# Token rows of experts 2 to 8 fetched by an indirect transfer in place of a product with the table

## What was changed

The normed tokens are stored once to device memory (`xh_rows`, 256 rows of 4 KB) by SyncE, after the first 11 units of the first expert have been issued. For each of experts 2 to 8, two matmuls of `G` with a column of token numbers (`ramp`) give the token of each slot; VectorE turns these into integers (`slot_token`); GpSimd issues an indirect transfer of 96 rows into `rows_`; and TensorE turns the rows with eight transposes into the same banks as before. The first expert keeps `gather`.

```diff
+        ramp = sb("ramp", [P, TT])
+        slot_token = sb("slot_token", [P, 1], I32)
+        rows_ = take(D)
+        xh_rows = nc.dram_tensor("xh_rows", (T, D), F32, kind="Internal").ap()
...
                     expert_unit(gw, dw, i)
+                if ps_no == 0:
+                    need(sp, xh_ready, 1, 8)
+                    for tt in range(TT):
+                        sp.dma_start(xh_rows[tt * P:(tt + 1) * P, :], xh[:, tt, :]).then_inc(rows_stored, 16)
...
+            def slot_tokens(v):
+                pe.wait_ge(g_ready.sem, v + 1)
+                pe.wait_ge(ramp_ready.sem, 1)
+                for tt in range(TT):
+                    ins = mm(ps[0:CAP, 7, 256:257], G[:, tt, :], ramp[:, tt:tt + 1], start=(tt == 0), stop=(tt == TT - 1))
+                ins.then_inc(slot_full.sem, 1)
+
+            def turn_rows(v):
+                pe.wait_ge(rows_fetched, 16 * v)
+                for r in range(2):
+                    for i in range(4):
+                        k = 4 * r + i
+                        ins = pe.transpose(ps[:, r, i * CAP:(i + 1) * CAP], rows_[0:CAP, k * P:(k + 1) * P], ident[0:CAP, 0:CAP])
+                    ins.then_inc(gat_full.sem, 1)
...
                     pe.wait_ge(gt_ready.sem, ve + 2)
+                    if ps_no == 0 and not last:
+                        slot_tokens(e)
                     down(v, 0, quad_rows(0))
 
                     gate_up(v, 2, (0, 1))
+                    if ps_no == 0 and not last:
+                        pe.wait_ge(slot_ready.sem, e)
                     turn(v, 1)
...
                     turn(v, 2)
-                    if not last:
+                    if ps_no == 0 and not last:
+                        turn_rows(e)
+                    elif not last:
                         gather(ve + 1)
                     down(v, 1, quad_rows(1)[4:])
...
+            do(pool.iota(ramp[:], pattern=[[P, TT]], base=0, channel_multiplier=1, allow_small_or_imprecise_dtypes=True), ramp_ready)
...
+            pool.wait_ge(rows_stored, 16 * TT)
+            for e in range(1, NE):
+                pool.wait_ge(slot_ready.sem, e)
+                if e > 1:
+                    pool.wait_ge(gat_full.sem, 2 * e)
+                pool.indirect_dma_start(out=rows_[0:CAP, :], out_offset=None, in_=xh_rows,
+                                        in_offset=bass.IndirectOffsetOnAxis(ap=slot_token[0:CAP, 0:1], axis=0)) \
+                    .then_inc(rows_fetched, 16)
...
                     choose(e - first + 1, g_ready)
+                    if ps_no == 0 and e < first + NE - 1:
+                        dve.wait_ge(slot_full.sem, e)
+                        if e > 1:
+                            dve.wait_ge(rows_fetched, 16 * (e - 1))
+                        dve.tensor_copy(slot_token[0:CAP, :], ps[0:CAP, 7, 256:257]).then_inc(slot_ready.sem, 1)
```

More of the change, by code:

```diff
@@ L423, in trunk @@
         router_s = flag("router_s", 2)
+        rows_stored = ctx.enter_context(nc.semaphore("rows_stored"))
+        rows_fetched = ctx.enter_context(nc.semaphore("rows_fetched"))
+        ramp_ready = flag("ramp_ready", 1)
+        slot_full = flag("slot_full", NE - 1)
+        slot_ready = flag("slot_ready", NE - 1)
         router_d = flag("router_d", 2)
```

## The program it belongs to

```python
def moe_swiglu(h, router_w, router_b, w_gate, w_up, w_down):
    tokens = h.reshape(-1, dm)                       # 256 x 1024, normed
    logits = tokens @ router_w + router_b
    top_logit, top_idx = lax.top_k(logits, TOP_K)    # 2 of 8
    gates = jax.nn.softmax(top_logit, axis=-1)
    ...                                              # slots of each expert: slot_tok, slot_gate
    xs = tokens[slot_tok].reshape(n_blocks, MOE_BLOCK, dm)

    def expert_block(args):
        xb, e = args
        return (jax.nn.silu(xb @ w_gate[e]) * (xb @ w_up[e])) @ w_down[e]

    ys = lax.map(expert_block, (xs, block_exp)).reshape(cap, dm)
    ys = ys * slot_gate[:, None]
    return jax.ops.segment_sum(ys, slot_tok, num_segments=n_tok)
```

## Baseline

| | before |
|---|---|
| median of 3 runs (lowest, highest) | 1505.9 us (1505.44, 1507.41) |
| profiled execution's own time | 1508.38 us |
| its span | 1506.7 us |
| TensorE busy, share of the span | 1419.7 us, 94% |
| VectorE / ScalarE / GpSimd busy | 445.7 / 187.0 / 159.7 us |
| mean granted TensorE clock | 0.979 of full |
| moved by DMA, mean | 349.18 MB, 232 GB/s |
| TensorE's share of the chain that ended last | 79% |

### One profiled run, no edit

How to read it: one execution, slowest core, us unless ns; L and a number is a source line. 1 busy time by engine, 2 the same in 40 slices (tenths; PEclk the granted TensorE clock), 3 DMA queues, 4 the chain that set the end, 5 groups by cost and what they waited for, 6 DMA issues and landing times.

```text
span 1506.7 us, 28763 instructions
## 1 busy us (share of the span) xinstructions
PE 1419.7 (94%) x12594; PEld 792.7 (53%) x12594; DVE 445.7 (30%) x849; ACT 187.0 (12%) x410; POOL 159.7 (11%) x232
## 2 busy tenths in 40 slices
PE   7878889999999998879899999999999999999998
PEld 6757764444444875765445345453453544535444
DVE  6998764000001388683210100200102001010010
ACT  2222221000001041321010000000000000000000
POOL 3432245000000215220000000000000000000000
PEclk9989999999999999999799999999999999999999
DMA  7311012544443331002399999999999999999996
GB/s 269 121 47 57 29 43 98 179 148 146 152 154 140 114 113 57 29 28 84 115 350 387 353 385 337 364 383 347 383 349 344 392 351 367 354 357 397 344 363 243
DMA packets 95730, 349.18 MB, mean 232 GB/s; under 512 B 10864, under 2 KB 10864, under 8 KB 95600
## 3 DMA queue, kind: packets, MB, share of 16 engines
q1 hardware_dynamic: 95600, 347.29, 62.2%
HBM read 346.20 MB, written 1.05 MB: 230 GB/s over the span
## 4 chain that ended last, share of the span: by engine, by line
PE 79%; DVE 17%; issue 2%; POOL 1%; ACT 1%; DMA 1%; DVEq 0%; SPq 0%; ACTq 0%; POOLq 0%
PE ps L1159 30%; PE ps L1197 15%; PE ps L1042 9%; PE ps L1065 5%; PE ps L737 3%; PE ps L1130 2%; PE ps L996 2%; PE ps L1118 2%; DVE arena L2010 1%; PE ps L1174 1%; DVE arena L1992 1%; PE ps L1026 1%; DVE arena L1993 1%; DVE arena L1889 1%; PE ps L884 1%
## 5 line engine op out<-in xcount | busy, mean ns | idle before, releaser
L1159 PE MATMUL ps<-ring,arena 128*32 128x512 f32 (+1 forms) x4608 | 463.7, 557 | 1.0 <-DVE arena L2226 0.7
L1159 PEld LDWEIGHTS ps<-ring,arena 128*32 128x32 f32 x4608 | 149.4, 110 | 299.2 <-issue 293.3
L1197 PE MATMUL ps<-ring,arena 128*32 128x256 f32 x4224 | 232.5, 379 | 0.0
L1197 PEld LDWEIGHTS ps<-ring,arena 128*32 128x32 f32 x4224 | 136.6, 110 | 91.8 <-issue 4.8
L2213 DVE TENSOR_TENSOR arena<-arena,ps 128x256 f32<-128x256 f32 (+1 forms) x72 | 27.8, 398 | 525.6 <-ACT arena L1537 525.6
L1042 PE MATMUL ps<-ring,arena 128*128 128x512 f32 x320 | 140.8, 593 | 2.8 <-DVE arena L2049 2.8
L737 PE MATMUL ps<-arena,ring 128*128 128x256 f32 x512 | 115.3, 385 | 0.0
L737 PEld LDWEIGHTS ps<-arena,ring 128*128 128x128 f32 x512 | 98.0, 193 | 17.5 <-issue 3.1
L1042 PEld LDWEIGHTS ps<-ring,arena 128*128 128x128 f32 x320 | 59.9, 190 | 75.2 <-issue 75.2
L1065 PE MATMUL ps<-ring,arena 128*128 128x512 f32 x176 | 77.2, 592 | 0.0
L2049 DVE TENSOR_TENSOR arena<-arena,ps 128x256 f32<-128x256 f32 x22 | 8.3, 417 | 202.1 <-ACT arena L1519 202.1
(11 more groups left out here) (368 smaller groups left out, 1242.2 us busy)
## 6 DMA issues: line engine op xcount, KB each, us to landing
ring<-in_gu_moe SPq DMA_DIRECT2D x352, 512.0 KB, 6.7
ring<-in_d_moe SPq DMA_DIRECT2D x176, 512.0 KB, 7.2
ring<-in_mix_w SPq DMA_DIRECT2D x60, 516.0 KB, 4.4
ring<-in_gu_dense SPq DMA_DIRECT2D x44, 512.0 KB, 3.5
ring<-in_d_dense SPq DMA_DIRECT2D x22, 512.0 KB, 3.5
sw<-in_small_w SPq DMA_DIRECT2D x2, 928.0 KB, 10.1
x<-in_x SPq DMA_DIRECT2D x2, 512.0 KB, 4.7
out_x<-x SPq DMA_DIRECT2D x4, 256.0 KB, 3.2
```

Source lines behind the costliest of these rows:

```text
L1159: ins = mm(o, xgT[:, k, cols(g)], m, start=(k == 0), stop=(k == KT - 1))
L1197: ins = mm(ps[cols(j), 4 + g, 0:256], stationary(q, u, g), w[:, 256 * j:256 * j + 256], start=(u == 0), stop=(u == D_UNITS - 1))
```

## A guess before measuring

TensorE's queue was taken to bound the expert stage, as long as the weights keep up: 1505.9 - 15.4 (gathers replaced) + 1 (given back to the weights) = 1491.5 us, range 1487 to 1502.

## Timing with the edit

The kernel needs nearly the same time, 0.44% less.

| | before | after |
|---|---|---|
| median of 6 runs (lowest, highest) | 1506.45 us (1505.44, 1507.41) | 1499.59 us (1497.08, 1502.64) |
| ratio, 95% interval | | 0.9956 [0.9943, 0.9968] |
| profiled execution, its span | 1508.38, 1506.7 us | 1502.64, 1500.7 us |
| first gather of the expert stage starts | 727.3 us | 729.9 us |
| from there to the end of the span | 779.4 us | 770.8 us |

The kernel became faster by 6.9 us, about half of the 14.4 us forecast. In the profiled execution the changed half of the span is 8.6 us shorter. The half before it is 2.6 us longer there. Of the change only two things stand in it, one small GpSimd instruction at its start and the store of the tokens, issued at 717.4 and landed at 721.3 us; the 2.6 us are there already at 707 us, ahead of the store.

A forecast was written before the change was run, and what follows sets the result against it.

The forecast's parts named there:

- TensorE has no gaps in the expert stage: Expert stage: matmuls stand end to end, so whatever leaves TensorE's queue shortens the stage if the weights keep up.
- The gathers' 3.8 us for each of seven experts: Expert stage: 3.81 us gathers become 1.1 us of transposes and 0.5 us of slot-number matmuls; 15.4 us saved in all.
- The rows have 30 us to arrive: Each expert's fetch: slot numbers known near 878 us, rows wanted at 909 us, so the fetch is off the path.
- I give back 1 us in all: Expert stage: shorter by 2.2 us and 0.39 MB longer per expert, weights come closer to setting the pace; 1 us lost.
- the prediction's own price of 0.95 us: DMA engines: 0.39 MB of fetched rows at 415 GB/s, in a stretch where they already run full.
- The strongest way to the other side: Fetch through few DMA engines, at worst one for 15 us: seven experts lose 7 us each, 1540 us; slower 0.09.
- The store of 1 MB at the start of the stage: Start of the expert stage: the store falls where the ring is full; no time was added for it.

## Looking back

### Why the direction was right and the size wrong

The forecast was 1491.5 us, 14.4 us faster; measured were 1499.59 us against 1506.45 us, 6.9 us faster. The main cause of that outcome: the shorter TensorE work was worth 16.6 us, and 9.1 of them were lost again because the fetch of each expert's rows takes the DMA engines just ahead of a stretch in which the weights land only 0.4 to 1.6 us before their use, so that TensorE waits for them. With one fetch in place of seven the loss was 1.4 us and the kernel took 1491.86 us; with half the rows it was 4.2 us and 1495.39 us; with the whole fetch 27 us earlier in the expert, where the weights need less than the DMA's full rate, it was 0.6 us and 1493.33 us. (In those three the kernel before took 1507.96 us.)

- TensorE has no gaps in the expert stage, so what leaves its queue shortens the stage. Right: every part of an expert that doesn't wait for weights kept its length to 0.02 us, and the gathers' time came off in full.
- The gathers' 3.8 us for each of seven experts become 1.1 us of turns and 0.5 us of slot numbers, 15.4 us saved. Right, a little low: 3.74 us became 0.81 and 0.56 us, 2.37 for each expert and 16.6 us in all.
- The rows have 30 us to arrive. Right: they landed 9.5 us after issue (8.8 to 10.5), and their last packet ended 24 to 26 us ahead of the turns that read them. The Trainium skill, "DMA: Bandwidth & Descriptors", section "Anatomy of one DMA — SWDGE (gpsimd) path", fits a transfer issued by GpSimd with 2.0 us plus its bytes over 436 GB/s; that would be an estimate of 2.9 us for 0.39 MB. This trace differs: 4.1 to 4.5 us passed before the first packet moved and 3.9 to 5.2 us while the packets moved, beside a full queue of weights. How much of either is due to the weights was not tried.
- The step that failed: "I give back 1 us in all". That is about one fetch at the prediction's own price of 0.95 us, and nothing says why the other six should be free. It had said just before that these 0.95 us fall where the engines already run full; the product with seven, 6.7 us, was not drawn. Measured: 9.1 us. The term was too small by two factors. There are seven fetches and not one. And each takes more than 0.95 us: its own packets hold every engine for 1.34 us if spread over all 16 (9.4 us in all), at 224 ns for 4 KB, and the weights' packets beside them took 209 ns in place of 159. Together the weights fell 2.0 us behind for each fetch. That the 9.4 us lie so near the 9.1 lost looks like chance: the weights fell behind by more, the ring covered a part, and with plain transfers of as many bytes, in place of the indirect ones, 9.1 us of packets cost 5.3.
- What made it invisible was the view of the waits before the change. TensorE's wait for weights of 2.1 and 0.4 us was read as room. It says only that the weights came in time, not by how much: in the first half of the third gate-and-up part, 0.4 to 1.6 us before their use. In that stretch, from 8 to 38 us after the start of the down units, the weights ran at 399 to 409 GB/s in every expert before the change, with the DMA engines busy throughout. The room was elsewhere: from 18 to 16 us ahead of the down units they ran at 204 GB/s in the mean of seven experts, with 3 units on their way in place of about 6.
- On the mechanism, the Trainium skill, "DMA: Bandwidth & Descriptors", section "Issuing engines are not separate DMA queues", says that transfers of GpSimd, ScalarE and SyncE run on the same 16 DMA engines and interleave. The traces show it: in the mean of seven experts, from 6 to 8 us after the start of the down units, the rows' queue made 126 GB/s and the weights 170, where before the change the weights made 403 at that place.
- The strongest way to the other side, that the rows run through few of the engines and hold each weight unit for 15 us, didn't happen: an expert's 112 packets were through in 3.9 to 5.2 us, at 1.3 to 1.4 us of each engine's time if spread over all 16.
- The store of 1 MB at the start of the stage was put at nothing. Right: it had landed 8.6 us ahead of the first gather, and the first gate-and-up part took 20.75 us against 20.74 before.

With the two large terms alone the sum is 1506.45 - 16.6 + 9.1 = 1499.0 us, against 1499.59 measured. Some of that closeness is luck, since the smaller terms of the traces are left out (1.4 us less in the first gate-and-up parts, 0.8 us more in expert 8, 0.4 us less in the first gather): with them the stage is 8.6 us shorter in the profiled executions, where the medians differ by 6.9. Left open: how much of the 2.0 us of each fetch the ring covers, why the loss falls from 1.9 us in expert 1 to 0.8 us in expert 7, and why plain transfers of the same rows lost 5.3 us where the indirect ones lost 9.1.

### What to carry to other kernels

When a second transfer is added beside a stream that feeds a saturated engine, look at the DMA rate of the stretch in which it will run, and at how long before their use the stream's pieces land, not at the engine's waits or at the mean share: small waits can hide a lead of nearly nothing. Price the added transfer for every repetition, by the packet times of both queues side by side, and if the stretch runs at the stream's top rate count on losing a good part of that: here 2.0 us for each fetch, of which 1.3 us were lost. Then look for a stretch in which the stream pauses because its buffers are full, and issue the transfer so that it moves there: here the same rows were nearly free 27 us earlier.

### What the runs showed of the hardware

- Packets of two queues took longer while they ran side by side. Packets of 4 KB out of the stored token rows took 220 to 224 ns (medians), and those of the weight stream took 209 to 215 ns between the first and the last packet of a fetch, where they took 159 ns in the rest of the stage. It was so for scattered rows through GpSimd's queue and for rows in order through ScalarE's, in a stretch at the weights' top rate and in one below it. What makes the packets longer was not tried.
- GpSimd was busy 0.94 us with an indirect transfer of 96 rows (mean of seven), and the first packet moved 3.2 to 3.5 us after the end of that instruction.
- Eight transposes of 96 by 128 elements of float32 took 0.81 us, 0.10 us each; the 16 matmuls that they replace took 3.74 us, 0.23 us each.
